# Expert weights by whole rows: 704-column chunks in the expert loop of a two-layer decoder

**Profiler page.** The page is one execution under the profiler, slowest core; times in us unless marked ns, Lnnn a source line. Parts: engine busy times, 40 slices in busy tenths (PEclk is TensorE's granted clock), DMA queues, the critical chain, the costliest instruction groups (busy, mean ns, idle before and its releaser), DMA issues.

```text
span 1312.4 us, 16779 instructions
## 1 busy us (share of the span) xinstructions
PE 1242.6 (95%) x6093; PEld 1032.3 (79%) x6094; DVE 654.5 (50%) x857; ACT 538.4 (41%) x723; POOL 53.5 (4%) x67
## 2 busy tenths in 40 slices
PE   7999999999999999999999999999978899999768
PEld 6889998578888887887678789987667788877557
DVE  5334544633333332322753345535575676677874
ACT  3225442442233322111632223322665565676742
POOL 0000000000000000000000000000001211131000
PEclk9999999999999999999999999999988999999979
DMA  6331122323333333330334653122397697789851
GB/s 194 97 97 49 49 65 60 101 80 96 96 96 97 97 115 107 92 88 21 111 93 87 67 100 50 49 82 71 108 332 250 207 331 238 250 294 323 286 225 56
DMA packets 199015, 174.12 MB, mean 133 GB/s; under 512 B 7601, under 2 KB 163313, under 8 KB 198961
## 3 DMA queue, kind: packets, MB, share of 16 engines
q1 hardware_dynamic: 195264, 160.01, 41.6%
q0 software_dynamic: 3120, 11.27, 2.3%
q10 hardware_dynamic: 576, 2.10, 0.4%
HBM read 164.19 MB, written 9.18 MB: 132 GB/s over the span
## 4 chain that ended last, share of the span: by engine, by line
PE 85%; DVE 5%; issue 3%; ACT 3%; DMA 3%; ACTq 0%; SPq 0%; DVEq 0%; POOLq 0%
PE bank L775 25%; PE bank L776 25%; PE bank L777 25%; DMA raw<-moe_w_down 2%; PE bank L1163 2%; PE bank L1164 2%; DVE w_lo L1797 2%; PE bank L869 1%; PE bank L1205 1%; PE bank L1139 1%; DVE x_exact L1915 1%; ACT w_hi L1650 1%; PE bank L1092 1%; PE bank L958 0%; PE bank L962 0%
## 5 line engine op out<-in xcount | busy, mean ns | idle before, releaser
L1797 DVE TENSOR_TENSOR w_lo<-raw,w_hi 128x1024 fp32r<-128x1024 f32 (+4 forms) x212 | 289.7, 1377 | 182.9 <-ACT w_hi L1321 131.4
L775 PE MATMUL bank<-x_hi,w_hi 128*128 128x512 f32 x672 | 264.6, 394 | 11.5 <-DVE w_lo L1797 4.5
L777 PE MATMUL bank<-x_hi,w_lo 128*128 128x512 f32 x672 | 262.7, 391 | 0.0
L776 PE MATMUL bank<-x_lo,w_hi 128*128 128x512 f32 x672 | 262.6, 391 | 0.0
L1321 ACT CAST w_hi<-raw 128x1024 fp32r<-128x1024 f32 (+3 forms) x133 | 143.1, 1076 | 214.5 <-PE bank L777 214.5
L775 PEld LDWEIGHTS bank<-x_hi,w_hi 128*128 128x128 f32 x672 | 126.8, 189 | 44.1 <-DVE w_lo L1797 7.3
L775 PE MATMUL bank<-w_hi,x_hi 128*128 128x256 f32 (+2 forms) x448 | 148.9, 332 | 12.5 <-issue 6.7
L777 PEld LDWEIGHTS bank<-x_hi,w_lo 128*128 128x128 f32 x672 | 126.7, 189 | 26.5
L776 PEld LDWEIGHTS bank<-x_lo,w_hi 128*128 128x128 f32 x672 | 126.7, 189 | 25.6
L776 PE MATMUL bank<-w_lo,x_hi 128*128 128x256 f32 (+2 forms) x448 | 146.1, 326 | 0.0
L777 PE MATMUL bank<-w_hi,x_lo 128*128 128x256 f32 (+2 forms) x448 | 146.1, 326 | 0.0
(11 more groups left out here) (344 smaller groups left out, 1873.7 us busy)
## 6 DMA issues: line engine op xcount, KB each, us to landing
raw<-ffn_w_gu SPq DMA_DIRECT2D x44, 512.0 KB, 3.8
raw<-moe_w_gu SPq DMA_DIRECT2D x24, 768.0 KB, 7.2
raw<-a_w_qkv SPq DMA_DIRECT2D x24, 512.0 KB, 3.8
raw<-moe_w_gu SPq DMA_DIRECT2D x32, 384.0 KB, 6.0
raw<-moe_w_down SPq DMA_DIRECT2D x16, 768.0 KB, 7.4
raw<-ffn_w_down SPq DMA_DIRECT2D x16, 704.0 KB, 4.5
raw<-kvf_w SPq DMA_DIRECT2D x16, 512.0 KB, 6.7
ring<-moe_w_down SPq DMA_DIRECT2D x16, 512.0 KB
```

Of the source, the lines that this page charges most:

```text
L775: pe.matmul(o, s_hi, m_hi, start=start, stop=False, skip_group_check=True)
L776: pe.matmul(o, s_hi, m_lo, start=False, stop=False, skip_group_check=True)
L777: return pe.matmul(o, s_lo, m_hi, start=False, stop=stop, skip_group_check=True)
L1797: return dve.tensor_tensor(dst, a, b, ALU.subtract)
```

**Timings so far.**

| what | before |
| --- | --- |
| median of three runs | 1316.58 us (1313.56 to 1320.18) |
| profiled execution, its time / its span | 1314.12 us / 1312.4 us |
| TensorE matmul busy over the span | 1242.6 us (95%) |
| VectorE, ScalarE busy | 654.5 us (50%), 538.4 us (41%) |
| `moe_w_gu` loads | 24 of 768 KB (7.2 us to landing), 32 of 384 KB (6.0 us) |
| TensorE waiting for the inner features `he` (960 to 1312 us) | 7.2 us in 5 waits |

**Reference program.**

```python
def swiglu(x, w_gu, w_down):
    g, u = jnp.split(x @ w_gu, 2, axis=-1)        # w_gu: (1024, 2*704)
    return (jax.nn.silu(g) * u) @ w_down          # w_down: (704, 1024)

def moe_swiglu(x, w_router, w_gu, w_down):
    logits = jnp.einsum('bsd,de->bse', x, w_router).astype(jnp.float32)
    top_val, top_idx = lax.top_k(logits, TOP_K)   # 2 of 8
    gates = jax.nn.softmax(top_val, axis=-1)
    ...
    for e in range(N_EXPERTS):
        out = out + gate_full[..., e:e + 1] * swiglu(x, w_gu[e], w_down[e])
    return out
```

**Change tried.** Gate and up weights are loaded as eight chunks of two contraction tiles by 704 columns, gate first, then up, each a row of 2,816 bytes. A chunk is used twice: its first 512 columns of both contraction tiles, then its last 192. Gate's and up's 192 columns go to two banks and are two matmuls instead of one of 384. Both parts of SiLU run after chunk 3. After the last up chunk all inner features are turned in one place, before the down projection; the first tile of the next expert is turned right behind them (for one or two tiles). ScalarE and VectorE prepare down chunk 10 after the turned features and chunk 11 after the next expert's tokens.

```diff
-    return (1536, 1536, 1024, 1536, 1536, 1024)[c] if c < 6 else 1536
+    return 2 * FE if c < 8 else 1536
...
-                for c in range(6):
-                    k0, nk, col = c % 3 * 3, (3, 3, 2)[c % 3], c // 3 * FE
+                for c in range(8):
+                    k0, col = c % 4 * 2, c // 4 * FE
...
-                    src = moe_w_gu[0][bass.ds(e, 1), k0 * P:(k0 + nk) * P, col:col + FW]
+                    src = moe_w_gu[0][bass.ds(e, 1), k0 * P:(k0 + 2) * P, col:col + FE]
...
-                for c in (6, 7):
...
-                    sp_eng.dma_start(raw_at[:, :, 0:FR], src[:, :, FW:FE].rearrange("e (k p) n -> p (e k) n", p=P)
-                                     ).then_inc(raw_loaded[s], 16)
-                    sp_eng.dma_start(raw_at[:, :, FR:2 * FR], src[:, :, FE + FW:2 * FE].rearrange("e (k p) n -> p (e k) n", p=P)
-                                     ).then_inc(rest_loaded[s], 16)
...
+            def wide_columns(c, n):
+
+                for t in range(n):
+                    for k in range(2):
+                        kk, b = c % 4 * 2 + k, t if c < 4 else up_bank(t, n)
+                        mm = x_columns(bank[b][:, :], t, n, kk, c, slice(k * FE, k * FE + FW), kk == 0)
                 return mm
...
+            def rest_columns(c, n):
+
+                for t in range(n):
+                    for k in range(2):
+                        kk, u = c % 4 * 2 + k, c // 4
+                        mm = x_columns(bank[rest_bank(u, t, n)][:, 0:FR], t, n, kk, c,
+                                       slice(k * FE + FW, (k + 1) * FE), kk == 0)
                 return mm
...
+                        wide_columns(c, n)
...
+                        rest_columns(c, n).then_inc(chunk_done, 1)
+                    expert_weights(e, 6)
+                    wide_columns(6, n)
+                    expert_weights(e, 7)
+                    wide_columns(7, n).then_inc(up_done, 1)
+                    rest_columns(6, n).then_inc(chunk_done, 1)
+                    rest_columns(7, n).then_inc(chunk_done, 1)
+                    turn_hidden(e, 0, n)
+                    turn_hidden(e, 1, n)
+                    if n <= 2:
+                        turn_first(e + 1)
                     expert_weights(e, 8)
 
                     pe.wait_ge(het_ready, 8 * e + TT)
...
-                    turn_hidden(e, 1, n)
```

On VectorE the product of SiLU and up moves from behind chunks 8 and 10 to behind chunk 9:

```diff
                 def body(n):
-                    for c in range(9):
...
+                    for c in range(7):
                         deep_lo(e, c + DEEP - 1)
...
+                    for half, f in enumerate((slice(0, FW), slice(FW, FE))):
+                        if half == 0:
+                            dve.wait_ge(up_done, e + 1)
+                        else:
                             dve.wait_ge(chunk_done, 4 * q0 + 12 * e + 8)
...
+                    turned_lo_parts(e, 0, n)
+                    turned_lo_parts(e, 1, n)
+                    deep_lo(e, 10)
```

More of the change, by code:

```diff
@@ L54 @@
     ("q1", 8, KD * P), ("k1", 8, KD * P), ("v1", 8, 4 * 256), ("o1", 8, KD * P),
-    ("proj1", 4, KP * 256), ("moe", NE * 12, CH), ("gate1", 8, KD * P),
+    ("proj1", 4, KP * 256), ("moe", NE * 12, 2 * FE), ("gate1", 8, KD * P),
 ]
@@ L110, in chunk_size, with up_bank, rest_bank, hidden_bank @@
 def chunk_size(c):
-    return (1536, 1536, 1024, 1536, 1536, 1024)[c] if c < 6 else 1536
[L115 to L122, removed]
+    return 2 * FE if c < 8 else 1536
+def up_bank(t, n):
+    return 4 + t if n <= 2 else t
+def rest_bank(u, t, n):
+    return (6 if u else 2) + t if n <= 2 else 4 + t
+def hidden_bank(half, t):
+    return 4 * half + t
 HALF = P // 2
@@ L466, in build @@
         y_summed = sem("y_summed")
-        rest_loaded = [sem(f"rest_loaded{i}") for i in range(2)]
+        up_done = sem("up_done")
         xg_loaded = sem("xg_loaded")
@@ L607, in _ @@
             with experts(nc, sp_eng) as e:
-                for c in range(6):
-                    k0, nk, col = c % 3 * 3, (3, 3, 2)[c % 3], c // 3 * FE
+                for c in range(8):
+                    k0, col = c % 4 * 2, c // 4 * FE
                     if c == 3:
                         sp_eng.wait_ge(xg_loaded, 16 * TT)
-                    src = moe_w_gu[0][bass.ds(e, 1), k0 * P:(k0 + nk) * P, col:col + FW]
+                    src = moe_w_gu[0][bass.ds(e, 1), k0 * P:(k0 + 2) * P, col:col + FE]
                     raw_free(e, c)
-                    sp_eng.dma_start(flat(c, nk, FW), src.rearrange("e (k p) n -> p (e k) n", p=P)
-                                     ).then_inc(raw_loaded[c], 16)
-                for c in (6, 7):
-                    s, raw_at = c % SLOTS, flat(c % SLOTS, 4, 2 * FR)
-                    src = moe_w_gu[0][bass.ds(e, 1), (c - 6) * 4 * P:(c - 5) * 4 * P, :]
-                    raw_free(e, c)
-                    sp_eng.dma_start(raw_at[:, :, 0:FR], src[:, :, FW:FE].rearrange("e (k p) n -> p (e k) n", p=P)
-                                     ).then_inc(raw_loaded[s], 16)
-                    sp_eng.dma_start(raw_at[:, :, FR:2 * FR], src[:, :, FE + FW:2 * FE].rearrange("e (k p) n -> p (e k) n", p=P)
-                                     ).then_inc(rest_loaded[s], 16)
+                    sp_eng.dma_start(flat(c % SLOTS, 2, FE), src.rearrange("e (k p) n -> p (e k) n", p=P)
+                                     ).then_inc(raw_loaded[c % SLOTS], 16)
                 for c in range(4):
@@ L1164, in packed_mm, with x_columns @@
                 return pe.matmul(o, s_both, m_lo, start=False, stop=stop, skip_group_check=True)
-            def x_columns(o, t, n, kk, c, w):
+            def x_columns(o, t, n, kk, c, w, start):
                 m_hi, m_lo = w_hi[c % DEEP][:, w], w_lo[c % DEEP][:, w]
                 if packed(t, n):
-                    return packed_mm(o, x_hi[:, kk, P:2 * P], m_hi, m_lo, kk == 0, kk == KD - 1)
+                    return packed_mm(o, x_hi[:, kk, P:2 * P], m_hi, m_lo, start, kk == KD - 1)
                 return mm3(o, x_hi[:, kk, t * P:(t + 1) * P], x_lo[:, kk, t * P:(t + 1) * P], m_hi, m_lo,
[L1172 to L1177, removed]
-                return mm
[L1180 to L1184, removed]
+                           start, kk == KD - 1)
+            def wide_columns(c, n):
[3 more added lines that the diff above has]
+                        mm = x_columns(bank[b][:, :], t, n, kk, c, slice(k * FE, k * FE + FW), kk == 0)
+                return mm
+            def rest_columns(c, n):
[4 more added lines that the diff above has]
+                                       slice(k * FE + FW, (k + 1) * FE), kk == 0)
                 return mm
@@ L1204, in turn_hidden @@
                     for i, k in enumerate(range(KE)[hidden_tiles(half)]):
-                        mm = pe.transpose(bank[hidden_bank(half, t, n)][:, i * P:(i + 1) * P],
+                        mm = pe.transpose(bank[hidden_bank(half, t)][:, i * P:(i + 1) * P],
                                           he[:, t, k * P:(k + 1) * P], ident[:, :])
@@ L1212, in body @@
                 def body(n):
-                    for c in range(8):
+                    for c in range(6):
                         expert_weights(e, c)
@@ L1218, in body @@
                             pe.wait_ge(banks_out, 8 * e + (4 if n <= 2 else 8))
-                        if c == 3:
+                        if c == 4 and n > 2:
+                            pe.wait_ge(silu_ready, 8 * e + 2 * TT)
+                        wide_columns(c, n)
+                        if c == 0:
                             pe.wait_ge(banks_out, 8 * e + 8)
[L1222 to L1229, removed]
+                        rest_columns(c, n).then_inc(chunk_done, 1)
[9 more added lines that the diff above has]
+                        turn_first(e + 1)
                     expert_weights(e, 8)
                     pe.wait_ge(het_ready, 8 * e + TT)
-                    if n > 2:
-                        pe.wait_ge(he_ready, 8 * e + 2 * TT)
                     for t in range(n):
@@ L1244, in body @@
                         mm.then_inc(chunk_done, 1)
+                    pe.wait_ge(het_ready, 8 * e + 2 * TT)
                     if n > 2:
-                        pe.wait_ge(het_ready, 8 * e + 2 * TT)
-                    turn_first(e + 1)
-                    pe.wait_ge(het_ready, 8 * e + 2 * TT)
+                        turn_first(e + 1)
                     turn_x(e + 1, after)
@@ L1646, in deep_hi @@
                     act.wait_ge(last_loaded[c - 10], 16 * e + 16)
-                if c in (6, 7):
-                    act.wait_ge(rest_loaded[c - 6], 16 * e + 16)
                 n = chunk_size(c)
@@ L1655, in hidden_hi @@
                     ks, w = hidden_tiles(half), HALF if packed(t, n) else P
-                    src = bank[hidden_bank(half, t, n)][:, 0:len(range(KE)[ks]) * P].rearrange("p (k t) -> p k t", t=P)
+                    src = bank[hidden_bank(half, t)][:, 0:len(range(KE)[ks]) * P].rearrange("p (k t) -> p k t", t=P)
```

(77 more changed lines are left out.)

**Outcome.** New time over old: 1.0082, so slower.

The changed kernel takes 1326.77 us (1324.51 to 1331.98, five runs) against 1316.58 us: a ratio of 1.0082, 95% interval 1.0060 to 1.0104. It is slower by 0.8%, about 10.8 us by the ratio (7.9 to 13.7 by its interval; the medians alone differ by 10.2). The time before, too, is the median of five runs. The profiled execution after is the one of 1331.98 us, the slowest of the five, so its trace shows some 5 us more than the median.

The account below looks back on a forecast made before the run. TensorE was taken to bound two-tile experts, the DMA engines the row of one-tile experts. Adding 8 us for three two-tile experts and 1 for the lone one-tile expert, less 2 for four one-tile experts, to 1316.6 gave about 1324 us (1311 to 1333).

Parts of the forecast that it names:

- the pairs: Expert loop, TensorE: two 192-column matmuls for one of 384 cost about 0.055 us more, 1.3 or 2.2 us an expert.
- the sum: Whole kernel: 1316.6 + 8 (two-tile experts) + 1 (lone one-tile expert) - 2 (four one-tile experts), about 1324 us.
- a cost of turning the features: TensorE has less to do during the last product, its cast and subtraction: an estimated 0.5 us an expert.
- Casts and subtractions keep their columns: Expert loop: casts and subtractions were taken as unchanged in columns, with no term for them in the sum.
- The packets: Loading queue: fewer packets, same bytes, save 1.6 us an expert; four one-tile experts counted at 0.5 us each, 2 us.
- The price of 12 ns a packet: Loading queue: estimated cost of a packet beside its bytes, from 45 ns for 820 bytes and 155 ns for 3,612.

**Why the prediction was right in the time and half right in the reasons.**

The predicted time of 1324 us (1311 to 1333), with slower by over 0.5% as the likeliest case, stands against 1326.8 us measured. The loss has two causes of about the same size: the place of one weight chunk in the queues of ScalarE and VectorE, and the pairs of narrow matmuls on TensorE. With both undone the changed kernel takes 1315.7 us, a ratio of 0.9987 to before (0.9965 to 1.0009), no slower than before. Only the pairs were in the sum. That the sum still came near is partly luck: the pairs were counted too high and a cost of turning the features was added that the runs don't show, and these made up for part of the 6.6 us left out.

**One of the two main causes was overlooked.** ScalarE and VectorE prepare the last down chunk behind the next expert's tokens. In the trace after ScalarE idles 3.58 us at the end of the third expert, waiting for a tile of tokens that TensorE turns in the middle of the down projection, with the last down chunk queued behind it; TensorE then waits 1.83 us for that chunk. With this chunk alone put back ahead of the tokens, the changed kernel takes 1320.9 us, a ratio of 1.0032 instead of 1.0082, 6.6 of 10.8 us, uncertain by about 3.6. The changed order put alone into the kernel before, which there moves the next expert's first gate chunk as well, costs 15 us (1331.8 us). What the place of that gate chunk costs by itself no run shows. The prediction dismissed it with "Casts and subtractions keep their columns". Their columns are the same; their place in an engine's queue is not. That line of the diff was described ahead of the prediction and not followed through the queue.

**The pairs: right in mechanism, too high.** Two matmuls of 192 columns for one of 384 were taken at 0.055 us more a pair, 13 us over all experts, of which most would show. A pair costs 0.043 us more (0.1095 us from start to start against 0.1763). The 384 columns cost a little more than the 0.17 us read for them, the 192 a little less than the 0.11 to 0.12 us estimated. With 384 columns in place of a pair the changed kernel gains 5.4 us (uncertain by about 3.6), and pairs alone cost the kernel before 6.3 us (2.8). The two-tile experts pay nearly in full, as argued (1.5 to 1.7 us each, where 40 pairs make 1.7); the last one-tile experts hide half or more behind waits they have anyway.

**Turning all features in one place was counted as a loss, 0.5 us an expert; the runs show none.** TensorE's waits for the features fell from 7.2 to 3.2 us in the changed kernel, but that isn't the turning's gain: with one matmul of 384 columns for a pair and the last down chunk early they are 7.1 us, as before, and with pairs alone in the kernel before they fall to 4.5 us. So the pairs' longer work probably covers part of these waits. No run took the turning out alone.

**The packets: the direction may be right, but no gain is clear of noise.** They were taken to save 1.6 us an expert of queue time, of which four experts would show 0.5 us each. With the loads split into rows of 2,048 and 768 bytes again the changed kernel takes 1331.6 us, 3.9 us more, but the intervals of the two overlap. The one expert that is plainly longer then is the seventh, by 1.9 us (30.04 instead of 28.12), and 1.4 us of that is longer matmul time of TensorE, whose granted clock is 0.51 for 3.4 us behind a wait of 2.0 us for the features; with whole rows that wait is 1.0 us and the clock stays at 1.00. The price of 12 ns a packet, estimated for the prediction, can't be read from the queue either: 16,640 packets fewer at that price would be 12.5 us of each DMA engine's time, but the loading queue's packets took 546.0 us an engine before (41.6% of 1312.4) and 546.8 after (41.1% of 1330.3), and two traces with the same loads, before and before with pairs alone, differ by 7.4 us. The Trainium skill, "DMA: Bandwidth & Descriptors", section "Why small descriptors are slow (HBM only)", gives each packet a fixed overhead on the engine's internal bus. The time with split loads goes that way, but no run here shows that overhead.

The sum by the runs: 6.6 us for the order and 5.4 us for the pairs make 12.0 of 10.8 us, and both undone together give back 12.5 us (uncertain by about 4). What is left of the change (longer rows, features turned in one place, the gate chunk's place) is then worth 1.7 us (from 4.6 us gained to 1.2 us lost): no gain that is clear of noise.

**What to carry to other kernels.**

When a diff moves work in an engine's queue, read what now stands in front of each instruction and what that waits for: a cast of 1.49 us behind a wait for TensorE's later result cost 6.6 us over the kernel, and the busy totals don't show it (ScalarE's went from 538.4 to 536.6 us here). Splitting a matmul to make loads longer has to be weighed by stage: it cost 1.5 to 2 us in each expert bound by TensorE and returned at most about 2 us in the one expert that waited longest for loads. The place of one chunk in the queue cost about as much as all the split matmuls. And a stretch of one trace has to be read with its granted clock: with pairs alone the third expert grew by 3.3 us, where its 24 pairs make 1.0, as the clock was 0.52 in its first 6.4 us and 1.00 there before.

**What the runs showed of the hardware that was not expected.**

Narrow matmuls do not get cheaper in proportion: 384 columns take 0.176 us from start to start, 256 columns 0.12 us, 192 columns 0.1095 us, and in the attention before 128 columns 0.11 us; the step from 384 to 256 saves 0.056 us, that from 256 to 192 only about 0.01 us, and that to 128 nothing.

The first expert is entered with TensorE idle for either 3.7 to 4.0 us (six of eight traces, put down to the last low part of its tokens) or 8.4 to 8.6 us, put down to "issue", that is, to nothing the profile shows (the trace after, and the one with 384 columns in place of pairs). Three other traces of the changed kernel, with the chunk early, with split loads, and with chunk early and 384 columns, show the short one, so it is not a fixed cost of the change, but the trace after holds 4.7 us of it; what sets it stays open. The second and third expert are entered behind 2.6 to 4.9 us without matmuls in all eight traces, that of the kernel before among them. The Trainium skill, "Runtime: NRT & Kernel Launch", section "Instruction fetch mechanics", says that a taken branch out of the fetched pages stalls for a fetch; these gaps stand at the entries of experts, where the code branches, but no run here shows the fetch itself.

A short wait can cost more behind it than in itself. In the trace after, the second expert begins behind 4.25 us without matmuls, and its first twelve matmuls take 4.7 us. With the chunk early it begins behind 2.63 us, and the same twelve take 2.6 us: the granted clock of the two stretches is 0.52 and 1.00, the lower level of 1.2 GHz and the higher of 2.4 GHz.
